# Sum of squares of the residual from dot products, behind two normed stages

### What is the reference?

```python
def rms_norm(x, g):
    xf = x.astype(jnp.float32)
    y = xf * lax.rsqrt(jnp.mean(xf * xf, axis=-1, keepdims=True) + RMS_EPS)
    return (y * g.astype(jnp.float32)).astype(x.dtype)

h = h + rms_norm(y @ w_out[l], norm_mix_post[l])       # normed stage 1
u = rms_norm(h, norm_mlp_pre[l])
f = jnp.square(jax.nn.relu(u @ w_mlp_in[l])) @ w_mlp_out[l]
h = h + rms_norm(f, norm_mlp_post[l])                  # normed stage 2
return h                                               # rms_norm_2 of it opens the second block
```

### Which lines change?

In both normed stages the row's sum of squares of the new residual x + r m is no longer taken from the new residual. Here x is the old residual, m the stage's sums times the gains, and r the root of the stage's norm. The kernel computes x.x + 2 r x.m + r r m.m: ScalarE squares m (`weighted_square`), VectorE takes 2 x.m (`tensor_tensor_reduce` in `weigh`), and three operations on 128x1 columns put them together in `add_normed`. The old x.x is the one that stands in column 0 of `st`. The order of the two engines' work in these stages is written anew. Left out of the diff below are four new semaphores and the wider `st`.

```diff
@@ -1405,13 +1409,29 @@
                     nc.scalar.activation(half_of(xs_of(v), t, c), half_of(xt, t, c), ACT.Copy,
                                          scale=cell(t, 3)).then_inc(u0_ready, 1)
 
-            def post(v):
-
-                for t in range(2):
-                    for c in range(2):
-                        wait_f(act, v, t, c)
-                        link(square(f_bank(v, t, c)[:], half_of(mix_t, t, c), t, 4 + c))
-                    root(t, 4).then_inc(f_root, 1)
+            def sums_square(v, t, c):
+
+                wait_f(act, v, t, c)
+                square(f_bank(v, t, c)[:], half_of(wide_t, t, c), t, 4 + c).then_inc(f_squared, 1)
+
+            def weighted_square(v, t, c):
+
+                act.wait_ge(f_weighted, 4 * (v - 1) + 2 * t + c + 1)
+                ins = square(half_of(mix_t, t, c), wide[:, 2048 + 1024 * t + 512 * c:2560 + 1024 * t + 512 * c], t, 10 + c)
+                ins.then_inc(f_dots, 1)
+
+            def sums_root(v, t):
+                act.wait_ge(f_squared, 4 * (v - 1) + 2 * t + 2)
+                root(t, 4).then_inc(f_root, 1)
+
+            def normed_by_dots(v, t):
+
+                act.wait_ge(x_square, 2 * (v - 1) + t + 1)
+                link(nc.scalar.activation(cell(t, 3), cell(t, 0), ACT.Ln, bias=eps[:], scale=1.0 / D))
+                link(nc.scalar.activation(cell(t, 3), cell(t, 3), ACT.Exp, scale=-0.5))
+                for c in range(2):
+                    act.wait_ge(x_ready, 4 * (v - 1) + 2 * t + c + 1)
+                    nc.scalar.activation(half_of(mix_t, t, c), half_of(xt, t, c), ACT.Copy, scale=cell(t, 3)).then_inc(u0_ready, 1)
 
             def u_high(e, t):
                 for c in range(2):
@@ -1420,11 +1440,32 @@
                     nc.scalar.activation(uhi[:, s, t * P:(t + 1) * P], full[:, s, t * P:(t + 1) * P],
                                          ACT.Copy).then_inc(u_hi, 1)
 
-            def turn(v, n, normed=False, silu=False):
+            def turn_normed(v, n, silu=False):
+
 
                 conv(n + 1)
-                if normed:
-                    post(v)
+                for c in range(2):
+                    sums_square(v, 0, c)
+                    if c == 0:
+                        weighted_square(v, 0, 0)
+                sums_root(v, 0)
+                weighted_square(v, 0, 1)
+                normed_by_dots(v, 0)
+                for c in range(2):
+                    sums_square(v, 1, c)
+                u_high(v, 0)
+                sums_root(v, 1)
+                for c in range(2):
+                    weighted_square(v, 1, c)
+                normed_by_dots(v, 1)
+                if silu:
+                    nc.scalar.preload_act_table_set(SILU)
+                u_high(v, 1)
+                conv(n + 2)
+
+            def turn(v, n, silu=False):
+
+                conv(n + 1)
                 norm(v, 0)
                 norm(v, 1, parts=(0,))
                 u_high(v, 0)
@@ -1598,7 +1639,7 @@
             conv(b + 2)
             conv(b + 3)
             conv(b + 4)
-            turn(1, b + 4, normed=True)
+            turn_normed(1, b + 4)
 
             def h_high(p):
                 act.wait_ge(h_turned, p + 1)
@@ -1624,7 +1665,7 @@
                     conv(b + at + 3)
                 elif at == 0:
                     conv(b + 3)
-            turn(2, b + len(MLP_ORDER), normed=True, silu=True)
+            turn_normed(2, b + len(MLP_ORDER), silu=True)
 
             def ffn(name):
                 b, p0, c0 = START[name], PIECE0[name], CHUNK0[name]
@@ -1877,9 +1918,8 @@
             def add_x(v, t, c):
 
                 s = slice(512 * c, 512 * c + 512)
-                w = F_WEIGHT[v] if v in F_WEIGHT else st[:, t, 7:8]
                 wait_f(dve, v, t, c)
-                link(nc.vector.scalar_tensor_tensor(out=mix_t[:, t, s], in0=f_bank(v, t, c)[:], scalar=w,
+                link(nc.vector.scalar_tensor_tensor(out=mix_t[:, t, s], in0=f_bank(v, t, c)[:], scalar=F_WEIGHT[v],
                                                     in1=crow[F_ROW[v]][:, s], op0=ALU.mult, op1=ALU.mult))
                 nc.vector.tensor_tensor(xt[:, t, s], xt[:, t, s], mix_t[:, t, s], ALU.add).then_inc(x_ready, 1)
 
@@ -1911,22 +1951,57 @@
 
             def add_all(v):
                 for t in range(2):
-                    if v not in F_WEIGHT:
-                        dve.wait_ge(f_root, 2 * (v - 1) + t + 1)
                     for c in range(2):
                         add_x(v, t, c)
 
+            def weigh(v, t, c):
+
+                s = slice(512 * c, 512 * c + 512)
+                dve.wait_ge(f_squared, 4 * (v - 1) + 2 * t + c + 1)
+                nc.vector.tensor_tensor(mix_t[:, t, s], f_bank(v, t, c)[:], crow[F_ROW[v]][:, s],
+                                        ALU.mult).then_inc(f_weighted, 1)
+                dve.wait_ge(f_weighted, 4 * (v - 1) + 2 * t + c + 1)
+                link(nc.vector.tensor_tensor_reduce(turned_t[:, t, s], xt[:, t, s], mix_t[:, t, s], 2.0,
+                                                    st[:, t, 8:9] if c else 0.0, ALU.mult, ALU.add, st[:, t, 8 + c:9 + c]))
+
+            def add_normed(v, t):
+
+                dve.wait_ge(f_root, 2 * (v - 1) + t + 1)
+                for c in range(2):
+                    s = slice(512 * c, 512 * c + 512)
+                    nc.vector.scalar_tensor_tensor(out=xt[:, t, s], in0=mix_t[:, t, s], scalar=st[:, t, 7:8], in1=xt[:, t, s],
+                                                   op0=ALU.mult, op1=ALU.add).then_inc(x_ready, 1)
+                    if c == 0:
+                        dve.wait_ge(f_dots, 4 * (v - 1) + 2 * t + 2)
+                        a, r = st[:, t, 10:11], st[:, t, 7:8]
+                        link(nc.vector.tensor_tensor(a, a, st[:, t, 11:12], ALU.add))
+                        link(nc.vector.scalar_tensor_tensor(out=a, in0=a, scalar=r, in1=st[:, t, 9:10], op0=ALU.mult,
+                                                            op1=ALU.add))
+                        nc.vector.scalar_tensor_tensor(out=st[:, t, 0:1], in0=a, scalar=r, in1=st[:, t, 0:1], op0=ALU.mult,
+                                                       op1=ALU.add).then_inc(x_square, 1)
+
+            def turn_normed(v, n, g, shift):
+
+                conv(n + 1)
+                weigh(v, 0, 0)
+                weigh(v, 0, 1)
+                add_normed(v, 0)
+                weigh(v, 1, 0)
+                make_full(v, 0, g, shift)
+                u_low(v, 0)
+                weigh(v, 1, 1)
+                add_normed(v, 1)
+                make_full(v, 1, g, shift)
+                u_low(v, 1)
+
             def turn(v, n, g, shift):
 
-                if v not in F_WEIGHT:
-                    conv(n + 1)
                 add_all(v)
                 if v == 6:
                     take_window(6, parts=(0,))
                 make_full(v, 0, g, shift)
                 u_low(v, 0)
-                if v in F_WEIGHT:
-                    conv(n + 1)
+                conv(n + 1)
                 make_full(v, 1, g, shift)
                 u_low(v, 1)
 
@@ -2145,7 +2220,7 @@
 
             b = START["mlp"]
             dve.wait_ge(row_in["mix_post"], 16)
-            turn(1, b, vec[:, vrow("mlp_pre")], None)
+            turn_normed(1, b, vec[:, vrow("mlp_pre")], None)
             take_window(1)
             conv(b + 2)
 
@@ -2163,7 +2238,7 @@
 
             b = START["ffn0"]
             dve.wait_ge(row_in["mlp_post"], 16)
-            turn(2, b, scal[:, SA["ffn0"], :], mods[:, 0, :])
+            turn_normed(2, b, scal[:, SA["ffn0"], :], mods[:, 0, :])
             take_window(2)
             conv(b + 2)
```

More of the change, by code:

```diff
@@ L238, in build @@
         scal = sb("scal", [P, 8, KT])
-        st = sb("st", [P, 2, 8])
+        st = sb("st", [P, 2, 12])
         csilu = sb("csilu", [P, KT])
@@ L346, in build @@
         f_root = sem("f_root")
+        f_squared = sem("f_squared")
+        f_weighted = sem("f_weighted")
+        f_dots = sem("f_dots")
+        x_square = sem("x_square")
         hi_done = sem("hi_done")
```

### What does the profiler show before the change?

How to read it: one execution, slowest core, us unless ns; L and a number is a source line. 1 busy time by engine, 2 the same in 40 slices (tenths; PEclk the granted TensorE clock), 3 DMA queues, 4 the chain that set the end, 5 groups by cost and what they waited for, 6 DMA issues and landing times.

```text
span 1378.0 us, 16387 instructions
## 1 busy us (share of the span) xinstructions
PE 1331.1 (97%) x6611; PEld 1096.2 (80%) x6611; DVE 926.6 (67%) x1015; ACT 661.1 (48%) x928; POOL 28.3 (2%) x56
## 2 busy tenths in 40 slices
PE   8998899999999999998999999999999998999998
PEld 8986577788887888888788888778888887788887
DVE  5277879676668776677866667866766775744444
ACT  5345675545456333445534445743333565544332
POOL 2200010000000000000000000000000000000000
PEclk9999999999999999999999999999999998999999
DMA  9997669677775787774778774587778532465551
GB/s 249 246 312 236 179 207 359 240 286 264 285 264 199 274 289 276 275 246 135 266 266 279 280 279 157 163 276 275 273 276 286 172 123 73 150 197 189 185 184 61
DMA packets 162763, 317.98 MB, mean 231 GB/s; under 512 B 7129, under 2 KB 108945, under 8 KB 153473
## 3 DMA queue, kind: packets, MB, share of 16 engines
q1 hardware_dynamic: 158800, 305.44, 64.7%
q0 software_dynamic: 3712, 11.45, 3.3%
q10 hardware_dynamic: 176, 0.05, 0.0%
HBM read 314.56 MB, written 1.84 MB: 230 GB/s over the span
## 4 chain that ended last, share of the span: by engine, by line
PE 84%; DVE 7%; DMA 4%; ACT 3%; issue 1%; SPq 0%; ACTq 0%; DVEq 0%
PE bank L733 26%; PE bank L735 25%; PE bank L734 25%; DMA raw<-in_w_in 2%; PE bank L830 2%; DVE full L1896 2%; PE bank L753 1%; DVE wlo L1829 1%; ACT whi L1368 1%; PE bank L756 1%; DVE xt L1884 1%; DVE mix L1882 1%; DMA ada<-in_ada_w 1%; PE bank L780 1%; DMA raw<-in_w_mlp_in 1%
## 5 line engine op out<-in xcount | busy, mean ns | idle before, releaser
L1829 DVE TENSOR_TENSOR wlo<-raw,whi 128x2048 fp32r<-128x2048 f32 x205 | 469.3, 2291 | 251.2 <-ACT whi L1368 251.0
L1368 ACT ACTIVATE whi<-raw 128x2048 fp32r<-128x2048 f32 x205 | 392.4, 1914 | 215.6 <-PE bank L735 179.3
L733 PE MATMUL bank<-whi,uhi 128*128 128x512 f32 (+2 forms) x1168 | 457.0, 391 | 15.6 <-DVE ulo L1909 4.9
L735 PE MATMUL bank<-whi,ulo 128*128 128x512 f32 (+2 forms) x1168 | 447.6, 383 | 0.0
L734 PE MATMUL bank<-wlo,uhi 128*128 128x512 f32 (+2 forms) x1168 | 446.6, 382 | 0.0
L733 PEld LDWEIGHTS bank<-whi,uhi 128*128 128x128 f32 x1168 | 221.6, 190 | 65.2 <-issue 20.2
L735 PEld LDWEIGHTS bank<-whi,ulo 128*128 128x128 f32 x1168 | 221.2, 189 | 43.9
L734 PEld LDWEIGHTS bank<-wlo,uhi 128*128 128x128 f32 x1168 | 221.7, 190 | 41.2 <-issue 1.0
L733 PE MATMUL bank<-whi,hsplit 128*128 128x512 f32 (+1 forms) x512 | 200.8, 392 | 0.0
L735 PE MATMUL bank<-whi,hsplit 128*128 128x512 f32 (+1 forms) x512 | 198.5, 388 | 0.0
L734 PE MATMUL bank<-wlo,hsplit 128*128 128x512 f32 (+1 forms) x512 | 198.3, 387 | 0.0
(11 more groups left out here) (260 smaller groups left out, 950.1 us busy)
## 6 DMA issues: line engine op xcount, KB each, us to landing
raw<-in_ffn_w_in SPq DMA_DIRECT2D x176, 512.0 KB, 4.8
ada<-in_ada_w SPq DMA_DIRECT2D x72, 1024.0 KB, 7.3
raw<-in_ffn_w_out SPq DMA_DIRECT2D x44, 1024.0 KB, 5.2
raw<-in_w_in SPq DMA_DIRECT2D x16, 1024.0 KB, 9.7
raw<-in_w_mlp_in SPq DMA_DIRECT2D x16, 1024.0 KB, 7.1
raw<-in_w_mlp_out SPq DMA_DIRECT2D x16, 1024.0 KB, 4.9
ada<-in_kv_ada_w SPq DMA_DIRECT2D x8, 1024.0 KB, 7.3
raw<-in_w_kv SPq DMA_DIRECT2D x8, 1024.0 KB, 5.1
```

The source lines that it names most:

```text
L733: nc.tensor.matmul(o, sh, mh, start=start, stop=False, skip_group_check=skip)
L735: return nc.tensor.matmul(o, sl, mh, start=False, stop=stop, skip_group_check=skip)
L1368: ins = nc.scalar.activation(whi[:, ring(n), :], raw[:, ring(n), :], ACT.Copy)
L1829: ins = nc.vector.tensor_tensor(wlo[:, ring(n), :], raw[:, ring(n), :], whi[:, ring(n), :].bitcast(F32), ALU.subtract)
```

### How long did it take before?

| | |
|---|---|
| median of three runs | 1377.57 us (1373.98 to 1379.47) |
| profiled execution, its own time | 1380.09 us, span 1378.0 us |
| granted TensorE clock, mean | 0.986 |
| TensorE (PE) busy | 1331.1 us, 97% |
| VectorE (DVE) busy | 926.6 us, 67% |
| ScalarE (ACT) busy | 661.1 us, 48% |
| chain that ended last | PE 84%, DVE 7%, DMA 4%, ACT 3% |

### What was predicted before the run?

TensorE, 97% busy, was taken as the bound. About 6 us lost in the second stage, and in the first a wait grown by over 1 us with half 1 some 4 us late, made about 9 us: 1386 us, range 1379 to 1394.

### Did it help?

Change in run time: +0.66%.

The changed kernel took 1387.77 us (median of five, 1383.82 to 1388.78), the kernel before 1378.78 us (median of five): 1.0066 of the time before, 95% interval 1.0047 to 1.0086, or 9 us more.

A forecast was written before the change was run, and what follows sets the result against it.

The forecast's parts named there:

- TensorE as the bound, and its two stops: Whole kernel: TensorE, 97% busy, bounds it; the change counts only where TensorE waits, near 232 and 427 us.
- Half 0 delayed by the exchange: Second stage: ScalarE and VectorE alternate for some 7 us, first transposes at about 434.5, before 433.2; first stage: over 1 us.
- strongest other side: Both stages: handoffs overlap better, the wait before half 0's transposes goes, half 1 stays hidden; about 1374 us, no separate chance.
- Half 0's input held up by a weighing of half 1: Second stage: VectorE weighs a half 1 piece first, so half 0's input and first weight blocks come 3.6 us later.
- Half 1's round exposed: Second stage: half 1's transposes near 446, before 440.14, about 6 us lost; first stage: half 1 some 4 us late.
- The total: Both normed stages together: about 9 us lost, for a predicted 1386 us.
- Nothing later gives it back: After the two normed stages: no later part of the kernel recovers the loss of about 9 us.

### Why was the prediction right?

Predicted was 1386 us, between 1379 and 1394, with 0.63 for a slower kernel and 0.27 for the same time; measured were 1387.77 us, and 1.0066 and 1.0058 of the time before in two sets of runs. Both intervals lie above 1, so the kernel is slower, though by less than 1%.

**The main cause.** After the change ScalarE squares half 1's sums only when half 0 is scaled, and VectorE, which may weigh a piece only behind that square, does half 1's whole round (weighing, reduction, addition, column operations) so late that TensorE gets half 1's transposes late. Counted from the last matmul of a stage's sums, these came 2.8 us later in the first normed stage and 4.2 us later in the second, 7.0 us of the 9. With only ScalarE's order changed (half 1's squares of the sums moved ahead of half 0's scaling, half 0's first weighted square put behind its root), and VectorE still busy for 934.4 us, the kernel stood at 1.0011 of the time before (0.9994 to 1.0027) instead of 1.0066. Half 1's squares moved alone left it at 1.0044 (1.0027 to 1.0061), which the time alone doesn't tell from no move; in the traces half 1 was scaled 1.2 and 1.9 us sooner in the two stages. And the old arithmetic, with nothing added and only half 1 put behind half 0, lost 5.1 us (1.0037, 1.0025 to 1.0049). The added work counts too, within this order: without the four reductions of a stage the changed kernel lost only 2.5 us (1.0018, 1.0005 to 1.0030).

**TensorE as the bound, and its two stops: right.** The prediction counted only what TensorE waits for at the two stages. Its busy time is 1331.1 us before and 1331.7 after, and it waits 9.5 us instead of 4.7 for the scaled halves, and 6.7 instead of 4.9 for the low part of the input. In a second profile of the changed kernel much of this stood as slower work at a lower granted clock: 2.6 us more waiting and 3.1 us more busy time.

**Half 0 delayed by the exchange: right in kind, too large in size.** The sum gave 7.2 us from the end of VectorE's weight split (427.29) to the transposes (434.5). In the trace after it is 6.3 us (431.89 to 438.15). The excess is spread over the terms, each counted with a handoff of 0.1. The largest part is the first square, 0.8 and a handoff: the next activation starts 0.63 us after it (432.53 to 433.16), because the 0.18 us read of its sum overlaps that. The reduction, a guess of 0.75, took 0.69 us and an 0.08 us read; the three column operations, guessed at 0.7, took 0.69 us from the start of the first (436.12) to the logarithm behind them on ScalarE (436.81). So half 0's transposes came 0.3 us later in the second stage, not 1.3, and 1.25 us later in the first, where over 1 was said; 0.28 us of these 1.25 are a weight split that began later in that execution. The prediction's strongest other side hung on handoffs that overlap better than counted; they did, but half 1 didn't stay hidden.

**Half 0's input held up by a weighing of half 1: right in what happens, not in why.** Said was 3.6 us for the input and the first weight blocks; measured were 2.3 us for the weights in the second stage. 1.0 us of the difference is the half 0 term again. The weighing itself holds nothing up: with half 1's squares moved forward VectorE still did it first, and made the input 0.77 us after half 0's transposes began (0.69 in the kernel before) instead of 2.63. What holds it up is the wait of 1.88 us for ScalarE's square.

**Half 1's round exposed: right, and the largest term.** Said were 6 and some 4 us; measured 4.2 and 2.8, and 0.3 us of the 2.8 are again the weight split that began later. Why VectorE was so late there the prediction put to its own order of work. Of the 4.2 us in the second stage ScalarE's place for half 1's squares made 1.84, and the exchange in half 0, on which the sum dwelt, 0.65. The 1.7 us that stay with both undone belong to VectorE's order and its added operations; VectorE's order in the changed kernel was not varied by itself.

**The total.** The sum of 9 us matched the 9.1 and 8.0 us of the two sets, but the stages account for 7.0, and its terms for them, 6 and some 4 us, were too large by 3: that the total came so close is in part luck. With intervals of 6.5 to 11.9 and 5.4 to 10.6 us the remainder of 1 to 2 us is not resolved. In the first profiled execution 1.5 us arose ahead of the stages, at a lower granted clock, in instructions that the change doesn't touch.

**"Nothing later gives it back": right.** From the sums of the second stage to the end the kernel took 949.9 us before and 954.0 us after, 4.1 us more, about as much as half 1's transposes lost in that stage (4.2). Single executions tell this to some 2 us: without the reductions this stretch took 954.4 us, though half 1's transposes were only 2.5 us late.

**What stays open.** By the recorded ratios ScalarE's new order brought back 6.5 to 7.6 us, by the medians 4.6 to 6.0, and by single profiled executions, from the first stage's sums to the end, 3.2 to 3.8 (1154.3 and 1153.7 us in the two profiles of the changed kernel, 1150.5 with the new order). The chain from VectorE's weight split to half 1's scaling, which repeats to 0.01 us in the two profiles of the changed kernel, puts it at 4.4 us and the whole loss at 6.8, an estimate that takes off what was hidden behind TensorE before. The intervals of all the times hold what this estimate gives, that of half 1's squares moved alone only at its end (3.7 us). Whether more than that was lost, and where, was not shown.

### What carries over to other kernels?

Dot products that take an operation off one engine's chain are not yet a shorter chain: count the handoffs of each half and look where the second half's first operation stands. Work that is added to an engine costs only where the order leaves it uncovered; here more than half of the loss went, by the times, when three operations were moved on the other engine. When a profiled execution is to show a few microseconds, cut its span at an instruction that all kernels share, and best at the one with which the chain in question begins.

### What did the runs show of the hardware?

TensorE's clock differed behind the same waits. In the kernel with half 1's squares forward and in the one with both moves, TensorE waited 1.17 us before the first weights and 1.81 us before half 1's transposes of the second stage. The granted clock of the 3.7 us behind these transposes was then full (2.4 GHz) in the one and 0.57 in the mean in the other. The windows, with the busy time of PE, PEld, DVE, ACT and POOL, the granted clock, DMA share and GB/s; first half 1's squares forward:

```profile
443.40:447.10 3.70, 3.64 (x18) 2.74 (x17) 3.60 (x11) 2.82 (x4) 0.00 (x0) 1.00 0.42 133
```

then both moves, with two of its matmuls:

```profile
446.80:450.50 3.70, 3.70 (x13) 2.93 (x11) 3.60 (x11) 2.81 (x4) 0.00 (x0) 0.57 0.39 131
...
447.75 0.63 PE L737 MATMUL bank<-whi,uhi 128*128 128x512 f32 x1
448.18 0.63 PE L738 MATMUL bank<-wlo,uhi 128*128 128x512 f32 x1
```

There the matmuls of 512 columns start 0.43 us apart, the level of 1.2 GHz; at the full clock they start 0.23 us apart. The Trainium skill, "TensorE: Matmul & The Clock Gate", section "Wait — 56ns, not 53.3ns?", gives 426.7 ns and 215.7 ns for the two levels; the trace agrees with the first, and for the second the 230 ns measured here decide. Eight gaps of 0.43 us, as in that execution, cost 1.6 us (an estimate, 8 times the 0.20 us between the two spacings), and even that is not always lost: when the changed kernel was run again, eight such gaps lay ahead of half 1's transposes of the second stage, the wait for these fell from 1.80 to 0.21 us, and the transposes came 16.28 us after the last matmul of the sums, where they had come after 16.26.

A column of one element is not free on VectorE: an addition took 0.15 us on 128x1 and 0.69 us on 128x512, a `scalar_tensor_tensor` 0.22 and 0.75 us. The Trainium skill, "VectorE: DVE Perf Modes", section "The TRN2 errata — SBUF-src ops pay a fixed extra latency per instruction", gives (N + 151)/0.96 ns for an fp32 addition, measured at 512 and 2048 elements; that makes 0.69 us at 512 and, as an estimate, 0.16 us at one element, and the trace agrees with 0.69 and 0.15.
